# Feed-forward and conformer layers by token chunk, with the depthwise convolution on VectorE

## The chip, the cores and the metric

The kernel runs on one core of a Trainium2 chip. The metric is the time of one execution in device microseconds (us), median of several runs. The time before the change is 2825.17 us, median of 3 runs (2824.15 to 2827.24).

## What is computed

One inference step of a two-layer decoder for 1024 prompt tokens and 8 sample tokens, 1032 in all, width 1024, float32. Layer 0 is a mixer (differential attention beside a gated DeltaNet) and a SwiGLU feed-forward; layer 1 is a conformer convolution module and a second feed-forward. Each has a residual add and an RMSNorm ahead of it. The change touches the part from the first feed-forward on. Cut to that part:

```python
def swiglu(x, wg, wu, wd):                      # 1024 -> 2816 -> 1024
    return (jax.nn.silu(x @ wg) * (x @ wu)) @ wd

def conformer_conv(xn, buf, w_pw1, b_pw1, w_dw, b_dw, ln_g, ln_b, w_pw2, b_pw2):
    a, gate = jnp.split(xn @ w_pw1 + b_pw1, 2, axis=-1)      # pointwise, 1024 -> 2048
    h = a * jax.nn.sigmoid(gate)
    x_ext = jnp.concatenate([buf.astype(h.dtype), h], axis=1)
    buf_new = x_ext[:, -(CONV_W - 1):]
    h = causal_dwconv(x_ext, w_dw) + b_dw                    # 31 taps per channel, along the tokens
    h = jax.nn.silu(layer_norm(h, ln_g, ln_b))
    return h @ w_pw2 + b_pw2, buf_new                        # pointwise, 1024 -> 1024

x = x + swiglu(rms_norm(x, norm_ffn[0]), ...)                # layer 0
x = x + conformer_conv(rms_norm(x, norm_mix[1]), ...)        # layer 1
x = x + swiglu(rms_norm(x, norm_ffn[1]), ...)
y = rms_norm(x, norm_final)
```

## The kernel before

Activations lie transposed: channels on the 128 partitions in 8 tiles (`KD`), the 1032 token columns (`TT`) along the free axis, in three chunks of 344 (`NCH`, `CH`). Each engine's instruction order is written out by hand, one function per engine and stage (`pe_rest`, `act_rest`, `dve_rest`, `sp_rest`, `pool_rest` call them in order), and semaphores tie them together. PSUM has 8 banks; six of them take the results of matmul jobs in rotation, two the sums of the norms.

**Feed-forward.** `ffn_pe` runs 11 rounds. A round takes six weight units (128 x 1024 each: two tiles of gate columns, two of up columns, two rows of the down matrix). Each unit is loaded once per layer into one of three raw buffers (`ffn_sp`, queue of SyncE), rounded to a high part `wh` on ScalarE (L2762) and its rest `wl` subtracted on GpSimd (L2832); a product is then three matmuls on split operands, high x high, high x low, low x high (`cut_products`, L2711 to L2713). A round has 12 up jobs of 24 matmuls (two tiles x three chunks x gate and up) and 24 down jobs of 6, 432 matmuls in all, each of 344 columns. ScalarE applies silu (L2768); VectorE multiplies gate and up (L2850), copies to the high part `hh` (L2852), subtracts the low part `hl` (L2853) and adds each down job to the residual (L2858), whose other input is in PSUM.

**Conformer.** `conf_pe` runs pointwise 1 as plain float32 products (L3041), 8 output tiles x 3 chunks x gate and value, then part of the last tile's taps as matmuls with diagonal weights (L3026), the LayerNorm means (L3055) and the first chunk's variance (L3071) as products with a matrix of ones, and pointwise 2 (L364, through `job`), whose second half goes together with the next norm (`bridge_pe`, `bridge_dve`, `bridge_act`). A float32 product of 344 columns stands in the trace as two records of one line. The depthwise convolution of a channel tile is shared out: 19 of 31 taps on VectorE (`conv`, L3222 and L3224), which keeps its sum in PSUM (`acc`), and 12 as a product on ScalarE (L3128) and an add on GpSimd (L2988). VectorE joins the two sums (L3229). A tap of VectorE reads one operand from SBUF and one from PSUM:

```python
def acc(n):
    return bank[:, 4 + 2 * (n % 2):6 + 2 * (n % 2), :]
step(dve.scalar_tensor_tensor(acc(n), src, w, acc(n), ALU.mult, ALU.add))
```

**Norms.** ScalarE squares (L289), VectorE folds the squares (L303), TensorE sums over channels (`norm_mm`, L316), ScalarE takes the root (L323, L325), VectorE scales (L330, `norm_apply`). For the feed-forward the scaled columns are split too (L2821, L2826).

**Around it.** `out_pe`, `out_act`, `out_dve` are the mixer's output projection ahead of the first feed-forward (L2399, the squares L1731, and 32 scalings of the sample state L2499). `final_pe` and its companions are the last norm, 9 x 8 transposes (L3305), copies to rows and the stores.

Of the kernel before, what the change touches and what calls it, by code (L numbers as in the profile page):

```python
# [169 lines left out]
def build(nc, a, o):  # L170

    with ExitStack() as ctx:
# [21 lines left out]
        ones = sb("ones", [P, P])  # L194
        triu = sb("triu", [P, P])
# [10 lines left out]
        pages = sb("pages", [1, P], I32)  # L206
        aw = sb("aw", [P, B, PG, H])
# [2100 lines left out]
        def add_out(dve, g, i, j, bias=None):  # L2308

            g.wait_full(dve, i, j)  # L2310
            n, c = 4 * i + j % 4, j // 4
            d = x[:, n, chunk(c)]
            if bias is None:
                dve.tensor_tensor(d, d, bank[:, j % 6, 0:CH], ALU.add).then_inc(g.free[j % 2], 1)
            else:
                dve.scalar_tensor_tensor(d, bank[:, j % 6, 0:CH], vcol(bias, n), d, ALU.add, ALU.add).then_inc(g.free[j % 2], 1)
        vecf = vec[:].rearrange("p k v -> p (k v)")

        def out_jobs(pe, g, i, c, slabs, xin, ready=None):

            for s in slabs:
                if c == 0:
                    wait_slab(pe, i, s)
                job(pe, g, i, 4 * c + s, [(s, KD)], lambda k, j: xin[:, k, chunk(c)], ready)

        def bridge_pe(pe, g, f, xin):

            for c in range(NCH):
                out_jobs(pe, g, 1, c, (0, 1), xin)
                if c == 2:  # L2330
                    norm_mm(pe, f.nn, 1)
                out_jobs(pe, g, 1, c, (2, 3), xin)
                if c == 1:
                    norm_mm(pe, f.nn, 0)
            w_rounds[1] += g.rounds

        def bridge_dve(dve, g, f, bias=None):

            for j in range(4, g.per):
                add_out(dve, g, 0, j, bias)  # L2340
            for j in range(4):
                add_out(dve, g, 1, j, bias)
            norm_add(dve, f.nn, 0)
            for j in range(4, 8):
                add_out(dve, g, 1, j, bias)
            norm_apply(dve, f.nn, 0, x, x_scaled, V_FFN0 + f.layer)
            norm_add(dve, f.nn, 1)
            add_out(dve, g, 1, 8, bias)
            stream_low(dve, f, 0)
            add_out(dve, g, 1, 9, bias)  # L2350
            norm_apply(dve, f.nn, 1, x, x_scaled, V_FFN0 + f.layer)
            add_out(dve, g, 1, 10, bias)
            stream_low(dve, f, 1)
            add_out(dve, g, 1, 11, bias)
            norm_add(dve, f.nn, 2)
            norm_apply(dve, f.nn, 2, x, x_scaled, V_FFN0 + f.layer)
            stream_low(dve, f, 2)

        def bridge_act(act, g, f, cut):

            def ready(c, m):
                j = 4 * c + 2 * m % 4
                for par in range(2):
                    g.wait_pair(act, m // 2, j, par)

            g.wait_full(act, 0, 0)
            act.wait_ge(misc_out, 16 * STORES)
            cut(0)
            cut(1)
            act.preload_act_table_set(LN_EXP)  # L2370
            norm_squares(act, f.nn, 0, x, ready)
            norm_root(act, f.nn, 0)
            norm_squares(act, f.nn, 1, x, ready)
            stream_high(act, f, 0)
            norm_root(act, f.nn, 1)
            stream_high(act, f, 1)
            norm_squares(act, f.nn, 2, x, ready)
            norm_root(act, f.nn, 2)
            stream_high(act, f, 2)
# [98 lines left out]
        def out_act(act, f, cut):  # L2478
# [18 lines left out]
            for j in range(4):  # L2497
# [7 lines left out]
            for q in range(2 * H, 3 * H):  # L2505
                on_root(act, q, ON_BANK[q])
# [13 lines left out]
            norm_root(act, f.nn, 2)  # L2520
            stream_high(act, f, 2)

        def out_dve(dve, step):
# [116 lines left out]
            norm_apply(dve, f0.nn, 2, x, x_scaled, V_FFN0)  # L2640
            stream_low(dve, f0, 2)


        class Ffn:
            UP, ROUND = 12, 12 + KD * NCH

            def __init__(self, layer, nn):
                self.layer, self.nn = layer, nn
                self.gemm = self.down = Gemm(g_sems, KF // 2, (self.ROUND - 1,) * 4)
                self.loads0 = layer * 6 * (KF // 2)  # L2650
                self.units0 = ATT_UNITS + self.loads0
                self.x0 = NCH + 2 * NCH * layer
                self.hid0 = layer * 6 * (KF // 2)

        HID = KD * TT
        SPL = HID + 4 * TT
        C1 = KD * (GL + TT)
# [58 lines left out]
        def ffn_pe(pe, f, nxt):  # L2716
# [37 lines left out]
            with pe.Fori(1, g.rounds - 1) as i:  # L2754
                body(i)
# [733 lines left out]
```

## Time and profile before

| | us |
|---|---|
| median of 3 runs | 2825.17 |
| time of the profiled execution | 2825.29 |
| its span in the trace | 2823.4 |
| output projection up to the first feed-forward matmul | until 915 |
| feed-forward of layer 0 | 915 to 1667 |
| conformer | 1667 to 2052 |
| feed-forward of layer 1 | 2052 to 2805 |
| last norm and stores | 2805 to 2823.4 |

How to read the rows further down. The page's first part gives each engine's busy time and instruction count (PE is TensorE's matmuls, PEld its weight loads, DVE VectorE, ACT ScalarE, POOL GpSimd). The stage table has per stretch its length, then busy time and count of each engine, the clock granted to TensorE as a share of 2.4 GHz, the DMA share and GB/s. A row of the groups by line has the line, engine, operation, output <- inputs, shapes, count, then busy time and the mean ns of one; neighbouring matmuls overlap, so that for them busy time divided by count is the step from one to the next, and the mean is not. A row of the timeline has start, duration, engine, line, operation, and in brackets the idle time before it with what ended it; x8 is eight instructions merged, from the first start to the last end. A row of the chain has start, duration, what. A row of DMA issues ends with the median us from issue to landing.

### The profile page before, as it was taken

Reading aid. Unit: us, or ns where it says so; the run is one execution under the profiler, and the core shown is the slowest. Engines: PE = TensorE matmul, PEld = TensorE weight load, DVE = VectorE, ACT = ScalarE, POOL = GpSimd, SP = SyncE. Lnnn points to the kernel's source line nnn. Section 1 sums busy time; section 2 is a strip of 40 time slices with the busy share of each in tenths; the row PEclk is TensorE's granted clock in tenths of the full one; section 3 lists DMA queues with packets and bytes.
Section 4 is the critical chain, followed back from the end, with each engine's and each line's share of the span. In section 5 each row is a group of like instructions: output and inputs, shape, how many; then the busy total and the mean of one; then the engine's idle time right before and its main releaser. Section 6 shows DMA issues by size and latency. Waiting matters only on the chain.

```text
span 2823.4 us, 41855 instructions
## 1 busy us (share of the span) xinstructions
PE 2756.2 (98%) x15649; PEld 2418.3 (86%) x15649; DVE 1421.5 (50%) x2692; ACT 859.2 (30%) x1500; POOL 674.3 (24%) x333
## 2 busy tenths in 40 slices
PE   7989999999989999999999999999999999999998
PEld 5876666689866999999999986665699999999998
DVE  4227778889956523223223258997353322322325
ACT  2227749744432211111111134555221111111113
POOL 0200025510001322222222107991022222222220
PEclk9999999999999999999999999999999999999999
DMA  4220067534672111111111111110121111111101
GB/s 165 77 87 8 16 198 220 179 99 142 177 247 75 60 49 53 47 45 45 45 45 45 38 30 45 37 38 3 45 83 45 45 45 52 52 45 45 45 23 61
DMA packets 211508, 204.42 MB, mean 72 GB/s; under 512 B 10477, under 2 KB 165714, under 8 KB 211116
## 3 DMA queue, kind: packets, MB, share of 16 engines
q1 hardware_dynamic: 200014, 186.27, 21.7%
q0 software_dynamic: 2992, 12.26, 1.4%
q10 hardware_dynamic: 8390, 4.40, 0.6%
q8 instruction: 70, 1.15, 0.2%
q14 instruction: 42, 0.34, 0.0%
HBM read 187.59 MB, written 17.14 MB: 73 GB/s over the span
## 4 chain that ended last, share of the span: by engine, by line
PE 62%; POOL 7%; DVE 2%; ACT 1%; DMA 1%; issue 1%; SPq 0%; POOLq 0%; DVEq 0%; ACTq 0%
PE bank L2711 17%; PE bank L2712 17%; PE bank L2713 17%; POOL big L2988 6%; PE bank L364 3%; PE bank L2399 3%; PE bank L3041 1%; DMA res_b<-park 1%; PE bank L316 1%; POOL big L2994 1%; DVE tmp L303 1%; DVE res_b L2858 0%; ACT big L2499 0%; DVE big L330 0%; DVE res_a L330 0%
## 5 line engine op out<-in xcount | busy, mean ns | idle before, releaser
L2711 PE MATMUL bank<-xh,wh 128*128 128x344 f32 x2112 | 675.3, 320 | 0.0
L2713 PE MATMUL bank<-xh,wl 128*128 128x344 f32 x2112 | 673.9, 319 | 0.0
L2712 PE MATMUL bank<-xl,wh 128*128 128x344 f32 x2112 | 673.5, 319 | 0.0
L2832 POOL TENSOR_TENSOR wl<-wring,wh 128x1024 fp32r<-128x1024 f32 x128 | 317.1, 2498 | 1111.5 <-ACT wh L2762 1111.4
L2850 DVE TENSOR_TENSOR tmp<-bank,tmp 128x344 f32<-128x344 f32 x132 | 68.1, 516 | 779.6 <-PE bank L2713 773.6
L2711 PEld LDWEIGHTS bank<-xh,wh 128*128 128x128 f32 x2112 | 397.4, 188 | 0.4
L2713 PEld LDWEIGHTS bank<-xh,wl 128*128 128x128 f32 x2112 | 396.8, 188 | 0.0
L2712 PEld LDWEIGHTS bank<-xl,wh 128*128 128x128 f32 x2112 | 396.0, 188 | 0.4
L2858 DVE TENSOR_TENSOR res_b<-res_b,bank 128x344 f32<-128x344 f32 x528 | 268.1, 512 | 200.0 <-PE bank L2713 199.7
L2711 PE MATMUL bank<-hh,wh 128*128 128x344 f32 x1056 | 339.2, 321 | 0.0
L2712 PE MATMUL bank<-hl,wh 128*128 128x344 f32 x1056 | 337.9, 320 | 0.0
L2713 PE MATMUL bank<-hh,wl 128*128 128x344 f32 x1056 | 336.4, 319 | 0.0
L2762 ACT ACTIVATE wh<-wring 128x1024 fp32r<-128x1024 f32 x128 | 128.7, 1052 | 550.0 <-PE bank L2713 539.7
L2768 ACT ACTIVATE tmp<-bank 128x344 f32<-128x344 f32 x132 | 60.1, 458 | 672.7 <-PE bank L2713 669.1
L3041 PE MATMUL bank<-res_a,wring 128*128 128x344 f32 x768 | 222.6, 452 | 0.0
L3041 PEld LDWEIGHTS bank<-res_a,wring 128*128 128x128 f32 x768 | 145.8, 190 | 75.8
L2988 POOL TENSOR_TENSOR big<-big 128x1024 f32<-128x1024 f32 x77 | 182.0, 2364 | 77.0 <-ACT big L3128 63.6
L2711 PEld LDWEIGHTS bank<-hh,wh 128*128 128x128 f32 x1056 | 198.9, 188 | 0.4
L2713 PEld LDWEIGHTS bank<-hh,wl 128*128 128x128 f32 x1056 | 198.4, 188 | 0.0
L2712 PEld LDWEIGHTS bank<-hl,wh 128*128 128x128 f32 x1056 | 198.0, 187 | 0.4
L1198 PE MATMUL bank<-res_b,wring 128*128 128x344 f32 x576 | 173.1, 456 | 0.0
L3224 DVE SCALAR_TENSOR_TENSOR bank<-big,vec,bank 128x1024 f32<-128x1024 f32 x126 | 162.4, 1289 | 3.9
(436 smaller groups left out, 3707.5 us busy)
## 6 DMA issues: line engine op xcount, KB each, us to landing
big<-in_cache_attn_k SPq DMA_DIRECT2D x128, 256.0 KB, 3.0
big<-in_cache_attn_v SPq DMA_DIRECT2D x128, 256.0 KB, 2.9
wring<-in_ffn_w_down SPq DMA_DIRECT2D x44, 512.0 KB, 3.3
wring<-in_ffn_w_gate SPq DMA_DIRECT2D x42, 512.0 KB, 3.9
wring<-in_ffn_w_up SPq DMA_DIRECT2D x42, 512.0 KB, 3.9
wring<-in_conv_w_pw SPq DMA_DIRECT2D x24, 512.0 KB, 4.0
wring<-in_w_in SPq DMA_DIRECT2D x20, 512.0 KB, 4.1
park<-res_a SPq DMA_DIRECT2D x1, 4128.0 KB, 11.2
```

The costliest lines, as they stand in the source:

```text
L364: mm = pe.matmul(bank[:, j % 6, 0:CH], wring[:, s, kk, :], rhs(k, j), start=(k == 0), stop=(k == total - 1))
L1198: mm = pe.matmul(bank[:, J % 4, 0:CH], wring[:, n % 4, k, :], res_b[:, k, chunk(c)], start=(k == 0), stop=(k == KD - 1))
L2399: mm = pe.matmul(bank[:, J % 4, 0:CH], w[:, k, :], mix[:, k, chunk(c)], start=(k == 0), stop=(k == KD - 1))
L2711: pe.matmul(bank_out, h, mh, start=(n == 0), stop=False)
L2712: pe.matmul(bank_out, h, ml, start=False, stop=False)
L2713: mm = pe.matmul(bank_out, l, mh, start=False, stop=(n == len(terms) - 1))
L2762: act.activation(wh[u][:, :], raw_w[u % WQ] if raw is None else raw, ACT.Copy).then_inc(wh_done, 1)
L2832: pool.tensor_tensor(wl[u][:, :], raw, wh[u][:, :].bitcast(F32), ALU.subtract).then_inc(w_cut, 1)
L2858: dve.tensor_tensor(x[:, n, chunk(c)], x[:, n, chunk(c)], bank[:, j % 6, 0:CH], ALU.add).then_inc(g.free[j % 2], 1)
L2988: step(pool.tensor_tensor(wacc[:, n % 2, :], wacc[:, n % 2, :], wprod[:, (n * (NPOOL - 1) + q - 1) % 2, :], ALU.add))
L3041: mm = pe.matmul(bank[:, pw1_bank(t, c, u), 0:CH], wring[:, 2 * t + u, k, :], xn[:, k, chunk(c)], start=(k == 0), stop=(k == KD - 1))
L3224: step(dve.scalar_tensor_tensor(acc(n), src, w, acc(n), ALU.mult, ALU.add))
```

## The change

From the first feed-forward on, everything runs by chunk of 344 tokens in six passes: three over the feed-forward of layer 0 (p = 0, 1, 2, one chunk each), three over that of layer 1 (p = 3, 4, 5). A pass has 11 iterations (`RO`) of 12 jobs: 4 up jobs of 24 matmuls, with the 8 down jobs of the iteration before between them, 144 matmuls in all. Every pass streams all weights of its layer again. Between the passes stand pointwise 1 and 2 of a chunk: pw1(0) after pass 1, pw2(0) and pw1(1) after pass 2, pw2(1) and pw1(2) after pass 3, pw2(2) inside pass 4. Their products are made of split operands like the feed-forward's, 24 matmuls a job, each weight unit cut on ScalarE and GpSimd and loaded once for each chunk.

The convolution of chunk c runs on VectorE alone, all 31 taps of 8 tiles (248 instructions of 344 columns), written out between the feed-forward's instructions of pass 2 + c (`begin`, `middle`, `end` take a number of taps each) and between the jobs of pw1. It reads `glu` in SBUF and keeps its sum in `x_scaled`, SBUF as well. The sums for the LayerNorm mean go to GpSimd (`mean_sum`, 7 adds of 344 columns a chunk) and TensorE sums `msum` once a chunk; the diagonal taps are gone. Also: `out_act` takes the last four heads' squares ahead of the 32 scalings and moves the third chunk's root and high part into pass 0; in pass 5 the first 5 of 8 row blocks of the result are transposed, copied and stored between the iterations, by ScalarE's queue.

```diff
+        hh = rounded("hh", "aw", 0, [P, 2, CH])
+        hl = rounded("hl", "aw", 2 * CH, [P, 2, CH])
+        glu = flat(HID, KD, GC)
...
+        def late_sp(sp):
...
+            def load(s, src, i=0):
+                sp.wait_ge(w_cut, lin(i, 6, ATT_UNITS + s - WQ + 1))
+                load_columns(s, raw_w[s % WQ], src)
...
+            def up(p, i, t):
...
+                for u in range(2):
...
+                    columns_job(pe, off(p, i) + o, uoff(p, i) + uo, SLOT[p], halves_cut(pe, 4 if LAYER[p] else 0, p % 3) if fresh else None)
+
+            def down(p, i, o=2):
+                pe.wait_ge(hid_cut, lin(i, 2, 2 * RO * p + 2))
+                wait_unit(pe, p, i, o + 1)
...
+            def body(p, i):
+                up(p, i, 0)
+                down(p, i)
+                up(p, i, 1)
+
+            def pw1(c):
+                for x in range(2 * KD):
...
+                    columns_job(pe, J, s, PW1_SLOT, halves_cut(pe, 1, c) if x == 0 else None)
...
+            def begin(p, i, taps=0):
+                conv(taps)
+                mult(p, i, 0, 0)
+
+            def middle(p, i, taps=0):
+                for n in range(KD):
+                    add(p, i, n)
+                    conv(taps)
+                split(p, i, 0, 0)
+
+            def end(p, i, taps=0):
+                conv(taps)
+                mult(p, i, 1, 10)
+                split(p, i, 1, 10)
...
+            def conv(count):
+
+                for r in range(min(count, NTAPS - tap[1])):
...
+                    d = x_scaled[:, k, CONV_SLOT[c] * CH:CONV_SLOT[c] * CH + w]
+                    src, col = glu[:, k, q:q + w], vec[:, k, V_WDW + q:V_WDW + q + 1]
...
+                        step.lagged(dve.scalar_tensor_tensor(d, src, col, d, ALU.mult, ALU.add))
...
+                    elif n and n < KD - 1:
+                        glu_read(n, c)
+                        conv(min(10, 2 * CW * ((n + 1) // 2) - tap[1]))
...
+            for p, c in ((2, 0), (3, 1)):
+                body(p, 0, 9, 1, 8)
...
+                for i in (5, 6, 7):
+                    body(p, i, 9, 1, 9)
+                conv_norm(p, c, 8)
+                pw2(c)
+                pw1(c + 1)
+
+            for i in range(7):
+                body(4, i, 9, 1, 9)
+            conv_norm(4, 2, 7)
+            pw2(2)
...
-            for j in range(4):
+            def decay(j):
...
-            s_act.wait(act, "row_copied", 1)
+
             for q in range(2 * H, 3 * H):
                 on_square(act, q)
+            decay(0)
+            on_root(act, 2 * H, ON_BANK[2 * H])
             norm_squares(act, f.nn, 0, x, ready)
```

`conv_norm` is three iterations with the LayerNorm of the chunk between their parts: centre and fold the squares in the first, scale in the second, a plain third. Iterations 1, 3 and 4 of passes 2 and 3 have 21, 17 and 20 taps and, in place of the others, a fold of squares, a norm's scaling and the low part of a split.

## Rows read from the trace of the kernel before

**Rows 1.** The page, busy time of each engine.

```profile
PE 2756.2 (98%) x15649; PEld 2418.3 (86%) x15649; DVE 1421.5 (50%) x2692; ACT 859.2 (30%) x1500; POOL 674.3 (24%) x333
```

**Rows 2.** Stage table: feed-forward 0 and conformer.

```profile
915.00:1667.00 752.00, 751.23 (x4766) 749.27 (x4765) 249.04 (x487) 111.94 (x153) 159.66 (x66) 1.00 0.15 45
1667.00:2052.00 385.00, 379.80 (x1308) 245.18 (x1306) 288.38 (x324) 175.51 (x216) 203.04 (x93) 1.00 0.13 36
```

**Rows 3.** Groups by line, TensorE, in the conformer (1667 to 2052 us).

```profile
L3041 PE MATMUL bank<-res_a,wring 128*128 128x344 f32 x768 | 222.6, 452 | 0.0
L364 PE MATMUL bank<-big,wring 128*128 128x344 f32 x384 | 112.2, 452 | 0.0
L3055 PE MATMUL bank<-big,ones 128*128 128x344 f32 x48 | 14.8, 454 | 1.7 <-DVE big L3264 1.7
L3026 PE MATMUL bank<-big,probs 128*128 128x512 f32 x32 | 14.1, 594 | 1.2 <-DVE big L3212 1.2
...
L3026 PE MATMUL bank<-big,aw 128*128 128x512 f32 x12 | 5.5, 592 | 0.0
```

**Rows 4.** Timeline, VectorE's multiply, the same place of two successive feed-forward rounds.

```profile
1128.22 0.52 DVE L2850 TENSOR_TENSOR tmp<-bank,tmp 128x344 f32<-128x344 f32 x1 [7.11 <-PE bank L2713]
...
1196.12 0.52 DVE L2850 TENSOR_TENSOR tmp<-bank,tmp 128x344 f32<-128x344 f32 x1 [7.11 <-PE bank L2713]
```

**Rows 5.** Groups by line in feed-forward 0 (915 to 1667 us).

```profile
L2858 DVE TENSOR_TENSOR res_b<-res_b,bank 128x344 f32<-128x344 f32 x263 | 133.5, 512 | 100.0 <-PE bank L2713 99.9
...
L2762 ACT ACTIVATE wh<-wring 128x1024 fp32r<-128x1024 f32 x64 | 64.4, 1052 | 275.0 <-PE bank L2713 269.9 <-DMA wring<-in_ffn_w_gate 2.1 <-DMA wring<-in_ffn_w_down 1.9
```

**Rows 6.** DMA issues of the page.

```profile
wring<-in_ffn_w_gate SPq DMA_DIRECT2D x42, 512.0 KB, 3.9
```

**Rows 7.** Timeline, GpSimd, six weight cuts back to back.

```profile
931.86 15.58 POOL L2832 TENSOR_TENSOR wl<-wring,wh 128x1024 fp32r<-128x1024 f32 x6 [26.23 <-ACT wh L2762]
```

**Rows 8.** Timeline, VectorE, beside those cuts and just after them.

```profile
937.36 2.62 DVE L2853 TENSOR_TENSOR hl<-tmp,hh 128x344 fp32r<-128x344 f32 x1
...
942.48 2.67 DVE L2853 TENSOR_TENSOR hl<-tmp,hh 128x344 fp32r<-128x344 f32 x1
...
945.60 2.03 DVE L2852 CAST hh<-tmp 128x344 fp32r<-128x344 f32 x1
...
948.64 0.34 DVE L2852 CAST hh<-tmp 128x344 fp32r<-128x344 f32 x1
949.02 0.52 DVE L2853 TENSOR_TENSOR hl<-tmp,hh 128x344 fp32r<-128x344 f32 x1
```

**Rows 9.** Timeline, VectorE, four scalar_tensor_tensor each, from the mixer.

```profile
706.59 1.13 DVE L1378 SCALAR_TENSOR_TENSOR tmp<-big,aw,tmp 128x128 f32<-128x128 f32 x4
...
708.62 1.76 DVE L1378 SCALAR_TENSOR_TENSOR tmp<-big,aw,tmp 128x128 f32<-128x128 f32 x4
```

**Rows 10.** Timeline, GpSimd, at the second of them.

```profile
708.17 1.27 POOL L1659 TENSOR_TENSOR wring<-big,rstd 128x512 f32<-128x512 f32 x1 [15.32 <-ACT rstd L2032]
```

**Rows 11.** Timeline in the convolution, VectorE's taps and one of GpSimd's adds.

```profile
1754.05 9.23 DVE L3224 SCALAR_TENSOR_TENSOR bank<-big,vec,bank 128x1024 f32<-128x1024 f32 x7
1754.12 2.36 POOL L2988 TENSOR_TENSOR big<-big 128x1024 f32<-128x1024 f32 x1 [0.18 <-POOL big L2988]
```

**Rows 12.** Timeline, VectorE, the scaling of a norm, GpSimd idle.

```profile
893.63 3.99 DVE L330 SCALAR_TENSOR_TENSOR big<-res_b,vec,rstd 128x344 f32<-128x344 f32 x8 [1.65 <-ACT rstd L325]
```

**Rows 13.** Timeline, TensorE, output projection.

```profile
838.23 1.52 PE L1737 MATMUL bank<-wring,ones 128*128 128x344 f32 x2 [4.67 <-ACT wring L1731]
...
846.19 4.79 PE L2399 MATMUL bank<-res_a,wring 128*128 128x344 f32 x16
```

**Rows 14.** Timeline and stage table, TensorE after an idle stretch.

```profile
800.26 7.17 PE L2399 MATMUL bank<-res_a,big 128*128 128x344 f32 x16 [4.20 <-DVE res_b L2529]
...
800.20:807.30 7.10, 7.04 (x17) 4.39 (x18) 6.63 (x22) 0.00 (x0) 0.00 (x0) 0.67 0.40 139
```

**Rows 15.** Chain of waits, its last matmuls.

```profile
2814.08 3.70 PE bank L3305 x32
```

More of the change, by code:

```diff
@@ L2305, in chunk_dve @@
                     page_column_in(dve, SAMPLE_AT[k], 2 * ((k + 1) % 2))
[L2308 to L2316, printed above, removed]
@@ L2317, in build @@
-        vecf = vec[:].rearrange("p k v -> p (k v)")
[L2319 to L2335, printed above, removed]
@@ new lines, in build, with lin, late, off @@
+        NJOBS, NUNITS = JOB[6] + KD, UNIT[6] + 2
+        full, free = g_sems["full"], g_sems["free"]
+        FIRST_JOB = g_sems["jobs"]
+        def lin(i, per, c):
+            return i * per + c
+        def late(p, i):
+            return KD if p == 4 and isinstance(i, int) and i == RO - 1 else 0
+        def off(p, i):
+            return JOB[p] + late(p, i)
+        def uoff(p, i):
+            return UNIT[p] + late(p, i)
+        def job_bank(J):
+            return bank[:, (J - FIRST_JOB) % 6, 0:CH]
@@ new lines, in conv, with conv_rest, glu_job @@
+                    tap[1] += 1
+                    if tap[1] % (2 * CW) == 0:
+                        step.settle()
+                        dve.sem_inc(pair_conv, 1)
+            def conv_rest(c):
+                conv(NTAPS)
+                assert tap == [c, NTAPS]
+            def glu_job(c, n):
+                J = PW1_JOB[c] + 2 * n + 1
+                dve.wait_ge(full, J + 1)
+                dve.wait_ge(free[0], J // 2 + 4)
+                dve.scalar_tensor_tensor(glu[:, n, HIST:GC], job_bank(J), vcol(V_BA, n), gates_tmp[:, n % 2, :], ALU.add, ALU.mult).then_inc(free[1], 1)
@@ new lines, in pw2, with conv_columns, centre @@
+            def pw2(c):
+                for n in range(KD):
+                    J = PW2_JOB[c] + n
+                    dve.wait_ge(full, J + 1)
+                    d = x[:, n, chunk(c)]
+                    dve.scalar_tensor_tensor(d, job_bank(J), vcol(V_BPW2, n), d, ALU.add, ALU.add).then_inc(free[J % 2], 1)
+            def conv_columns(c):
+                return x_scaled[:, :, chunk(CONV_SLOT[c])]
+            def centre(c):
+                d = conv_columns(c)
+                dve.wait_ge(mu_in, c + 1)
+                for k in range(KD):
+                    dve.tensor_tensor(d[:, k, :], d[:, k, :], rstd[:, c, :], ALU.subtract).then_inc(centred, 1)
@@ new lines, in late_dve @@
+            begin(0, 3)
+            middle(0, 3)
+            stream_low(dve, f0, 2)
+            end(0, 3)
+            with dve.Fori(4, 9) as i:
+                step.enter(i - 4, 2)
+                body(0, i)
+            step.leave(5)
+            begin(0, 9)
+            middle(0, 9)
+            history()
+            end(0, 9)
+            body(0, 10)
+            body(1, 0)
+            begin(1, 1)
+            middle(1, 1)
+            sums(dve, 2, 0)
+            end(1, 1)
+            body(1, 2)
@@ new lines, in late_dve @@
+            begin(5, 4)
+            middle(5, 4)
+            for k in range(KD):
+                last = dve.scalar_tensor_tensor(x_scaled[:, k, CH:CH + Y_OLD], x[:, k, 2 * CH - Y_OLD:2 * CH], vcol(V_FIN, k),
+                                                rstd[:, 1, CH - Y_OLD:CH], ALU.mult, ALU.mult)
+            step(last)
+            end(5, 4)
+            with dve.Fori(5, RO - 1) as i:
+                step.enter(i - 5, 2)
+                body(5, i)
+            step.leave(RO - 6)
+            body(5, 10)
```

1367 lines of the change are left out of this document (747 added, 620 removed).

## The prediction, made before the changed kernel ran

> **What bounds the kernel now.** First the busy times: TensorE is busy 98% of the span, no other engine over 50% [rows 1]. Then the stage table, to see whether that holds in the part that changes. It does: the first feed-forward 751 of 752 us, the conformer 380 of 385, at the full clock [rows 2]. So up to here the time is TensorE's work, and two questions remain: how much of it the change takes away, and whether another engine becomes the bound once three token chunks are no longer done per weight load. The second is asked of the groups and of the timeline of VectorE and GpSimd together, because the convolution of a chunk now lies on the one and three times the weight cuts on the other.
>
> **TensorE's sum.** The feed-forward keeps its matmuls. A round is 67.90 us (1128.22 to 1196.12) for 432 of them [rows 4], 0.157 us each.
> - Pointwise products: 576 float32 products, two records each, cost 222.6 + 112.2 = 334.8 us by busy time [rows 3], or 0.290 a record. Split they are 1728 x 0.157 = 271.6: -63.
> - Diagonal taps, 44 records: 14.1 + 5.5 = 19.6 [rows 3]: -19.
> - Means, 48 records of 0.29 become 6: 13.9 to 1.7: -12. The first chunk's variance, 16 records to 4: -3.
> - Idle between the conformer's steps, 385 - 380 = 5 [rows 2]: -5.
> - Output projection: TensorE waits 4.67 us for squares that stand behind the scalings [rows 13]; now they go first: -4.5.
> - Tail: 32 transposes of the last rows cost 3.7 us on the chain [rows 15] and go in step with the scaling now: -4.5; the 40 transposes of the first rows move into pass 5, on TensorE: +4.5.
> - 66 iterations for 22 rounds: I allow 0.1 us for each further loop end, which no row has by itself, +5, and +1 for weights that come late at the start (units 2 and 3 are wanted after two jobs, 7.5 us, not after six).
> Sum -100.5. The sum stands against the profiled execution, 2825.3 us (span 2823.4 and 1.9 around it); the median of the runs is 0.1 under that. If nothing but TensorE counted, the time would be **2724.8**.
>
> **Loads.** An iteration is 144 matmuls, 67.9 / 3 = 22.6 us, and takes six units of 0.5 MB: 139 GB/s for 45, a DMA share of 0.15 [rows 2] grown to about 0.45. A load lands in 3.9 us [rows 6], and its buffer comes round every three units: 3.9 + ScalarE's 1.05 [rows 5] and GpSimd's 2.36 [rows 11], 7.3 us, where 11.3 are there. Each cut is six units ahead of its use. I put nothing on the path; what hides it is this margin, and it would be gone only if a load took over 7.9 us.
>
> **VectorE and GpSimd.** VectorE per iteration, by itself: 8 adds of 0.51 [rows 5], whose last 0.08 us overlap what follows (my estimate), two multiplies of 0.52 [rows 4], two copies of 0.34 and two subtractions of 0.52 [rows 8]: about 6.2 us. A tap is a scalar_tensor_tensor over 344 columns, SBUF on both inputs, as the norm's scaling: 3.99 us for eight, a step of 0.49 [rows 12]. With 25 taps: 6.2 + 12.2 = 18.4 us, less than 22.6. GpSimd by itself: six cuts took 15.58 us with VectorE between them [rows 7]; alone I take 2.36 each, its add of the same 1024 columns [rows 11], 14.2 us. So each alone fits under TensorE. Together they don't:
> - While GpSimd cuts back to back from 931.86 to 947.44 [rows 7], VectorE's subtraction takes 2.62 and 2.67 us in place of 0.52, its copy 2.03 in place of 0.34; that copy ends at 947.63, 0.19 us after the last cut [rows 8]. An operation of VectorE that starts during a cut waits for the cut's end.
> - The same for a scalar_tensor_tensor with two SBUF inputs: four of them take 1.76 us for 1.13 [rows 9], 0.63 more, where a GpSimd add runs from 708.17 to 709.43 [rows 10] and they start at 708.62: the first runs from 709.4.
> - It does not hold with an operand in PSUM: seven taps of the convolution before take 1.32 us each beside GpSimd's adds [rows 11], and the add to the residual keeps its 0.51 [rows 5]. That is how the kernel before keeps its taps clear of GpSimd, and the change puts the sum of the taps into SBUF.
>
> [...]
>
> **The iteration with taps.** VectorE works in order, so a cut that comes while taps are due costs it 2.36 less what it can do meanwhile. That is the fixed part of a tap, 0.15 us (estimated: 128 columns step at 0.28 [rows 9], 344 at 0.49 [rows 12], so 344 columns of reading are 0.34), and, in the middle, an add of 0.43. Between taps alone 2.2 us, in the middle 1.8; I take 2.0, as the taps stand about half and half by time. Six cuts: 12.1 us. VectorE's iteration is then 18.4 + 12.1 = 30.5 with 25 taps, 31.0 with 26, against 22.6. What is late: `split` of the iteration, and with it `hid_cut`, for which the next down jobs wait on TensorE; and behind the taps the adds and multiplies that give the banks back. TensorE runs at VectorE's pace.
> - Iterations 0 to 7 of passes 2 and 3 and 0 to 6 of pass 4, 23 of them (those with fewer taps have a norm's scaling, a fold or a low part instead, about as long): 23 x 8.2 = +189.
> - pw1: for each of six output tiles glu 0.5 + 10 taps 4.9 + two cuts 4.4 = 9.8 us against 48 x 0.157 = 7.5. +13.6 a chunk, of which the last tile, without taps, gives back 1.6: +36 for three.
> - The first iteration of each LayerNorm: centre and fold, priced like 14 taps, with 7 left over: 26 us, +10 for three. The second: about 22.6, nothing.
> - The mean's adds, 7 of some 0.9 us (from 2.36 for 1024 columns), two thirds on VectorE's path: +12.
> - After the last full iteration the down jobs start right at the split and not 6 us behind it: -6 a chunk, -18.
> Sum +229. **2724.8 + 229 = 2954 us**, rounded; against the median the same.
>
> **Bounds of the unknown.** No row has a convolution beside cuts in this density. From below: the two engines share only the reads, 6 x 2.36 + 25 x 0.34 + 1.1 for copies and subtractions = 23.8 us an iteration (+27), and pw1 at 10 x 0.34 + 4.7 = 8.1 (+11): 2763. From above: every cut costs its whole 2.36, iteration 32.6 (+230), pw1 10.1 (+47), the rest +35: 3037. VectorE's order is fixed and adds can hide at most one per cut, so the value is near the upper end.
>
> **Rivals.**
> 1. *The lock does not bind* (chance 0.06): taps slip between cuts without loss, for instance because cuts fall where VectorE waits anyway. TensorE stays the bound, **2725**. For it: VectorE alone has 4 us free per iteration and the weights are 15 us ahead, so a late cut is harmless. Against it: VectorE, not GpSimd, is the one that loses, and it has 18.4 of 22.6 us to do.
> 2. *The port is all that counts* (0.08): 23.8 to 26.5 us an iteration, **2763 to 2825**. This ends faster than before. It decides from about 100 us over 26 iterations' worth of taps, 3.9 each: an iteration under 26.5 us is faster, over it slower. Against it: it needs adds, multiplies and the gaps between taps to lie under cuts, nearly all.
> 3. *TensorE's clock falls* (0.07): with 23 of 31 us busy and waits of about 4 us before the down jobs, the granted clock may drop. After 4.2 us idle, 16 matmuls took 7.17 us for 4.79, at a granted 0.67 [rows 13, 14]. Once or twice an iteration that is 2.4 to 4.8 us, covered by TensorE's 8 us of slack. If it stays at 1.2 GHz (344 / 1.2 = 0.287 us a matmul) an iteration is 41 us: +18.7 x 23, **up to 3150** in all.
> 4. *The ring of loads binds* (0.03): at over 7.9 us a load all 66 iterations stretch; at 9 us an iteration is 2 x 12.4 = 24.8, under VectorE's in the passes with taps, 43 others +2.2: **3050**.
>
> **How the numbers follow.** My forecast, VectorE in order behind the cuts, has 0.76. Its own range is 2890 to 3037 (an iteration of 28 to 32.6). The range given, 2860 to 3045, leaves out 1, most of 2 and part of 3. About 0.2% is what a measurement of this kernel can tell from no change. Faster: rival 1, rival 2 and a trifle of the forecast, 0.14. Within 0.2%: 0.01. Slower: 0.85.
>
> **What the changed profile would show.** Right: in the passes with taps the starts of two iterations lie 30 to 31 us apart, against 22.7 in passes 0, 1 and 5; taps that start during a cut last up to 2.8 us; their mean is about 1 us, not some 0.55; VectorE is busy over 95% there and TensorE has waits on `hid_cut` and banks; GpSimd's cuts come to 2.4 to 2.8 us. The pointwise products run at 0.157 a matmul, and the early chunks' passes have no gap. Wrong: taps at some 0.55 beside cuts, and iterations of 22.7 us throughout (rival 1); iterations of 24 to 26 (2); a granted clock near 0.5 there (3); waits of ScalarE's cuts on DMA (4).

## The result, and the profile of the changed kernel

The changed kernel takes 3028.59 us (median of 4 runs, 3024.85 to 3034.65) against 2824.66 us (4 runs, 2823.5 to 2827.24): ratio 1.0728, 95% interval 1.0715 to 1.0741. It is slower by 204 us. The forecast was 2954 in a range of 2860 to 3045.

Busy time of each engine, from the page (compare [rows 1]): TensorE has fallen from 98% to 91%, and VectorE has doubled.

```profile
span 3023.0 us, 45171 instructions
PE 2743.8 (91%) x16127; PEld 2522.3 (83%) x16127; DVE 2113.8 (70%) x3293; ACT 1143.6 (38%) x1771; POOL 1370.9 (45%) x601
```

The stage table (busy us and count of PE, PEld, DVE, ACT, POOL, then granted clock, DMA share, GB/s) of 260 us with taps of the convolution, then of everything from the first feed-forward on:

```profile
1480.00:1740.00 260.00, 203.64 (x1167) 199.86 (x1166) 256.88 (x318) 67.32 (x78) 134.40 (x55) 0.88 0.33 98
...
900.00:3000.00 2100.00, 1873.11 (x11330) 1848.13 (x11328) 1481.99 (x1902) 685.40 (x799) 1217.70 (x491) 0.94 0.39 118
```

In the first, VectorE works 257 of 260 us and TensorE 204: the bound has changed engines, though GpSimd works only half the time and the loads (98 GB/s) are easy. Why VectorE is that full is in the groups by line, here with shapes apart for the first two. Most of it is the taps, 0.57 us each where GpSimd is idle:

```profile
L3358 DVE SCALAR_TENSOR_TENSOR big<-big,vec 128x344 f32<-128x344 f32 x480 | 410.8, 907 | 0.4
L3358 DVE SCALAR_TENSOR_TENSOR big<-big,vec 128x336 f32<-128x336 f32 x240 | 206.0, 913 | 0.1
...
L3315 DVE TENSOR_TENSOR hl<-gates_tmp,hh 128x344 fp32r<-128x344 f32 x132 | 148.2, 1123 | 4.5
L3314 DVE CAST hh<-gates_tmp 128x344 fp32r<-128x344 f32 x132 | 117.6, 891 | 2.3
```

The extra time sits in single instructions. In the timeline (start, duration, engine, line), GpSimd cuts two units (first row), and beside them one subtraction and one tap of VectorE take 2.6 and 2.7 us; the tap after the cuts takes 0.57:

```profile
1577.38 5.18 POOL L3249 TENSOR_TENSOR wl<-wring,wh 128x1024 fp32r<-128x1024 f32 x2
...
1577.65 2.63 DVE L3315 TENSOR_TENSOR hl<-gates_tmp,hh 128x344 fp32r<-128x344 f32 x1
1580.20 2.73 DVE L3358 SCALAR_TENSOR_TENSOR big<-big,vec 128x344 f32<-128x344 f32 x1
1583.08 0.83 DVE L3356 TENSOR_SCALAR big<-big,vec 128x344 f32<-128x344 f32 x2
1583.82 0.57 DVE L3358 SCALAR_TENSOR_TENSOR big<-big,vec 128x344 f32<-128x344 f32 x1
```

The second multiply of two successive iterations, 32.4 us apart (1588.44 to 1620.88), where TensorE needs 22.6:

```profile
1588.44 0.50 DVE L3310 TENSOR_TENSOR gates_tmp<-bank,gates_tmp 128x344 f32<-128x344 f32 x1
...
1620.88 0.50 DVE L3310 TENSOR_TENSOR gates_tmp<-bank,gates_tmp 128x344 f32<-128x344 f32 x1
```

TensorE's waits from 900 us on (total, times, longest) come to 226 us in these four; the first is the low part `hl`, which stands behind everything that VectorE is late with:

```profile
PE bank L2815 <- DVE hl L3315: 164.5, 28, 8.8
PE bank L2815 <- DVE gates_tmp L3310: 27.3, 8, 5.9
PE bank L2703 <- DVE tmp L2696: 18.4, 5, 6.5
PE bank L2815 <- DVE big L3372: 15.4, 6, 3.3
```

### The profile page after: what moved, and what is told of

The parts are those of the page before. It is cut to its first block and busy times, and to the rows that moved or that the text cites. A ratio compares the mean times of both kernels' runs of the same rounds, so it can differ in the third digit from the quotient of the medians.

```text
span 3023.0 us, 45171 instructions
## 1 busy us (share of the span) xinstructions
PE 2743.8 (91%) x16127; PEld 2522.3 (83%) x16127; DVE 2113.8 (70%) x3293; ACT 1143.6 (38%) x1771; POOL 1370.9 (45%) x601
## 5 line engine op out<-in xcount | busy, mean ns | idle before, releaser
L3249 POOL TENSOR_TENSOR wl<-wring,wh 128x1024 fp32r<-128x1024 f32 x466 | 1194.8, 2582 | 836.3 <-ACT wh L2997 835.1
L2815 PE MATMUL bank<-xh,wh 128*128 128x344 f32 x2688 | 863.3, 321 | 0.7 <-DVE res_b L3322 0.7
L2817 PE MATMUL bank<-xh,wl 128*128 128x344 f32 x2688 | 859.0, 320 | 0.0
L2816 PE MATMUL bank<-xl,wh 128*128 128x344 f32 x2688 | 857.6, 319 | 0.0
L2997 ACT ACTIVATE wh<-wring 128x1024 fp32r<-128x1024 f32 x466 | 483.1, 1055 | 975.9 <-PE bank L2817 834.2
L3358 DVE SCALAR_TENSOR_TENSOR big<-big,vec 128x344 f32<-128x344 f32 (+1 forms) x720 | 616.9, 909 | 0.5
L2815 PE MATMUL bank<-hh,wh 128*128 128x344 f32 x1056 | 375.5, 356 | 207.7 <-DVE hl L3315 164.5
L2815 PEld LDWEIGHTS bank<-xh,wh 128*128 128x128 f32 x2688 | 506.4, 188 | 2.6 <-issue 1.2
L1200 PEld LDWEIGHTS bank<-res_b,wring 128*128 128x128 f32 x576 | 109.2, 190 | 57.5 <-issue 1.6
L3315 DVE TENSOR_TENSOR hl<-gates_tmp,hh 128x344 fp32r<-128x344 f32 x132 | 148.2, 1123 | 4.5
L3314 DVE CAST hh<-gates_tmp 128x344 fp32r<-128x344 f32 x132 | 117.6, 891 | 2.3
```

Source lines behind the costliest of these rows:

```text
L1200: mm = pe.matmul(bank[:, J % 4, 0:CH], wring[:, n % 4, k, :], res_b[:, k, chunk(c)], start=(k == 0), stop=(k == KD - 1))
L2815: pe.matmul(bank_out, h, mh, start=(n == 0), stop=False)
L2816: pe.matmul(bank_out, h, ml, start=False, stop=False)
L2817: mm = pe.matmul(bank_out, l, mh, start=False, stop=(n == len(terms) - 1))
L2997: act.activation(wh[s % 6][:, :], raw_w[s % WQ] if where is None else where, ACT.Copy).then_inc(wh_done, 1)
L3249: pool.tensor_tensor(wl[s % 6][:, :], raw_w[s % WQ] if raw is None else raw, wh[s % 6][:, :].bitcast(F32), ALU.subtract).then_inc(w_cut, 1)
```

## The experiments

What had to be told apart: whether the 204 us come from VectorE's lock with GpSimd's weight cuts, and if so how much through the taps and how much through the other operations with two SBUF inputs; and whether the length of a cut matters or only how much cutting there is. All of them start from the changed kernel.

**1. The taps' sum in PSUM.** Two PSUM banks hold the running sum, so that a tap has one SBUF input; the matmul jobs rotate over four banks instead of six and wait for the release that belongs to that.

```diff
-            return bank[:, (J - FIRST_JOB) % 6, 0:CH]
+            return bank[:, (J - FIRST_JOB) % 4, 0:CH]
...
-                        step.lagged(dve.scalar_tensor_tensor(d, src, col, d, ALU.mult, ALU.add))
+                        held = bank[:, 4 + v, 0:w]
+                        step.lagged(dve.scalar_tensor_tensor(held if q < CW - 1 else d, src, col, held, ALU.mult, ALU.add))
```

> The changed kernel with the sum of the taps in PSUM (two banks kept for it, so the matmul jobs rotate over four banks and not six); each tap but the last of a channel then has one SBUF input. Lock theory: a tap steps at about 0.5 us whatever GpSimd does, VectorE's iteration with taps is 6.2 + 12.5 us plus what copies, subtractions and norms lose, the iterations of passes 2 to 4 go from 31 to 32 us to about 22.7, and the time is about 2790 us (2760 to 2830), less than the 2825 of before. Rival 'clock': with TensorE no longer waiting it would rise too, so this run alone does not tell it apart. Rival 'VectorE simply has too much work, or four banks are too few': iterations stay over 26 us, time over 2880.

Measured: 2828.62 us (12 runs), ratio to the kernel before 1.0017 (1.0009 to 1.0026). Not slower than before by more than a trifle, but 39 us above what I expected, and at the upper edge of its range. A tap is 0.57 us now (its group by line):

```profile
L3359 DVE SCALAR_TENSOR_TENSOR bank<-big,vec,bank 128x344 f32<-128x344 f32 (+1 forms) x696 | 355.2, 569 | 0.5
```

TensorE's waits for VectorE in this kernel, from 900 us on:

```profile
PE bank L2815 <- DVE hl L3315: 35.6, 10, 4.8
PE bank L2815 <- DVE gates_tmp L3310: 21.3, 8, 5.3
PE bank L2703 <- DVE tmp L2696: 18.4, 5, 6.5
```

So 200 us of time went with one operand's place (the edit also takes two banks from the jobs, which was not tried alone), and waits of 75 us stay, though the taps no longer meet the cuts. The time is still 4 us above the kernel before: the work saved on TensorE has not arrived yet.

**2. Two of 31 taps.** The 29 taps between the first and the last are left out.

```diff
-                    if q == 0:
+                    if 0 < q < CW - 1:
+                        pass
+                    elif q == 0:
```

> The changed kernel with only the first and the last of the 31 taps of each channel (part of the convolution is left out). Every load, weight cut, product and norm stays. Lock theory: iterations of passes 2 to 4 at 22.7 us; what is left over the 2725 of TensorE's sum is what norms, splits and centring lose behind weight cuts, 40 to 60 us: about 2780 us (2755 to 2810). Rival 'streaming the weights three times or the chunk order is what costs': 2900 or more.

Measured: 2779.62 us (one run). 3028.6 - 2779.6 = 249 us is the price of the taps.

**3. Narrow cuts.** GpSimd's subtraction covers 128 of the 1024 columns from the seventh unit on; the rest of the low parts is left out. Every instruction and wait is kept.

```diff
-                pool.tensor_tensor(wl[s % 6][:, :], raw_w[s % WQ] if raw is None else raw, wh[s % 6][:, :].bitcast(F32), ALU.subtract).then_inc(w_cut, 1)
+                w = D if isinstance(j, int) and j == 0 and s < 6 else 128
+                pool.tensor_tensor(wl[s % 6][:, 0:w], (raw_w[s % WQ] if raw is None else raw)[:, 0:w], wh[s % 6][:, 0:w].bitcast(F32), ALU.subtract).then_inc(w_cut, 1)
```

> The changed kernel, all taps, but GpSimd's subtraction for the low part of a weight unit covers 128 of its 1024 columns from the seventh unit on (most low parts are left out or stale). The number of GpSimd instructions, waits and loads stays, their time goes from 2.4 to about 0.45 us. Lock theory: taps about 0.55 us, iterations 22.7 us throughout, about 2735 us (2715 to 2765). Rival 'VectorE has too much work by itself': iterations in passes 2 to 4 stay over 26 us and the time over 2850.

Measured: 2721.14 us (4 runs), ratio 0.9636 (0.9622 to 0.965). The stage table of this kernel:

```profile
900.00:2700.00 1800.00, 1793.94 (x11354) 1784.14 (x11353) 980.28 (x1906) 687.96 (x801) 303.59 (x491) 1.00 0.46 138
```

The down jobs' products on `hh` (groups by line from 900 us on), in the changed kernel and then in this one; the idle time before them is 207.7 against 2.7 us:

```profile
L2815 PE MATMUL bank<-hh,wh 128*128 128x344 f32 x1041 | 370.7, 356 | 207.7 <-DVE hl L3315 164.5 <-DVE gates_tmp L3310 27.3 <-DVE big L3372 15.4
```
```profile
L2815 PE MATMUL bank<-hh,wh 128*128 128x344 f32 x1056 | 338.9, 321 | 2.7 <-DVE hl L3316 1.5 <-DVE gates_tmp L3311 0.8 <-DVE res_b L3323 0.4
```

TensorE is busy 1794 of 1800 us with all 31 taps on VectorE. The cuts' width is all that differs, and it is worth 3028.6 - 2721.1 = 307 us. Of these, 249 go when the taps are taken out and 2779.6 - 2721.1 = 58 stay for the rest. That split is one of the changed kernel, with the taps left out first: where the taps stay and only their sum moves to PSUM, experiment 1 still lies 2828.6 - 2721.1 = 107 us above this one. The other operations cost more when VectorE has the taps to do as well; how much of the 107 comes from having four banks was not tried. Nor do the loads bind: 138 GB/s here.

**4. 17 of 31 taps.** As in experiment 2, with `15 < q < CW - 1` left out.

> The changed kernel with 17 of the 31 taps of each channel (14 are left out, all from the later part of each channel pair). Lock theory: while taps run an iteration is as long as in the changed kernel (31 us), the rest of the pass 22.7; or, as the taps come to an end sooner in each chunk, about 14/31 of what e2 saves is saved: about 2890 us (2850 to 2930). Rival 'the loss has a threshold, the last few taps make it': 2800 or less.

Measured: 2891.66 us (one run), 137 less than with all taps for 14 of 29 taken away; half would be 120. The price goes about with the number of taps, a little steeper at the full count. That VectorE's spare time is used up first is my reading, from two single runs.

**5 and 6. Cuts in four pieces**, with the sum in PSUM (5) and in SBUF as in the changed kernel (6).

```diff
+                for r in range(4):
+                    part = slice(r * D // 4, (r + 1) * D // 4)
+                    last = pool.tensor_tensor(wl[s % 6][:, part], (raw_w[s % WQ] if raw is None else raw)[:, part], wh[s % 6][:, part].bitcast(F32), ALU.subtract)
+                last.then_inc(w_cut, 1)
```

> The taps' sum in PSUM as in the first experiment, and GpSimd's low-part subtraction of every weight issued as four of 256 columns instead of one of 1024, nothing left out. Theory (VectorE's operations with two SBUF inputs start only between GpSimd's subtractions, so what one of them waits goes with the length of one subtraction): the scalings by the norm, the centring and the splits that stood behind a cut of 2.58 us stand behind one of some 0.65 us plus a fixed part, so about three quarters of the 58 us that they cost go: 2825 - 43 = about 2780 us, range 2750 to 2805. Rival (the two engines share the port by time, and the length of a cut does not matter, only how much of it there is): no change from the first experiment, 2820 to 2835 us, or slower by the fixed cost of three more instructions per cut.

> The changed kernel with each of GpSimd's low-part subtractions in four pieces of 256 columns and nothing else altered, so that the taps still have their sum in SBUF. Theory (after each subtraction one operation of VectorE gets in, whatever the subtraction's length): the 90 taps' operations of an iteration find up to four times as many gaps, a tap waits about 0.65 us where it waited 2.58 us once in several; what is left is the fixed part. Most of the 249 us that the taps cost then go, and some of the 58 us: 2780 to 2880 us. Rival (what counts is GpSimd's total time on the port, 13 to 15 us of 22.6 in an iteration, which the pieces do not reduce): the taps still wait that long in sum and it stays within 2990 to 3060 us.

Measured: experiment 5, 2774.25 us, ratio 0.9812 (0.9794 to 0.983): faster than the kernel before, and 54 under experiment 1. Experiment 6, 2912.48 us, ratio 1.0314 (1.0298 to 1.033): 116 under the changed kernel, but between the two expectations; my theory of the taps was wrong there. The taps have not become faster, by their group in experiment 6:

```profile
L3361 DVE SCALAR_TENSOR_TENSOR big<-big,vec 128x344 f32<-128x344 f32 (+1 forms) x720 | 619.2, 911 | 0.5
```

The timeline of the same kernel shows why:

```profile
1603.65 2.99 DVE L3361 SCALAR_TENSOR_TENSOR big<-big,vec 128x344 f32<-128x344 f32 x3
...
1603.32 3.93 POOL L3251 TENSOR_TENSOR wl<-wring,wh 128x256 fp32r<-128x256 f32 x4
```

Tap and piece take turns: three taps in 2.99 us beside four pieces in 3.93, each about 1.0. Four short waits weigh as much as one long one. What became shorter is the longest wait of some single operations: `hl` fell from 1.12 to 0.73 us on the mean, and a scaling by a norm takes at most 1.07 us where it took up to 2.76. The copy to `hh` went the other way, from 0.89 to 1.68 us on the mean, three times over 19 us (experiments 10 to 12 are about that). Most iterations with taps took 27 to 30 us. Which of the shorter waits gave the 116 us was not tried.

**7, 8, 9. The second half's product in PSUM**, with the taps' sum in PSUM and the cut in 4, 8 and 1 pieces.

```diff
-                mult(p, i, 1, 10)
-                split(p, i, 1, 10)
+                wait_job(dve, p, i, 11)
+                wait_job_read(dve, p, i, 10)
+                b = job_bank(off(p, i) + 11)
+                step(dve.tensor_tensor(b, b, gates_tmp[:, 1, :], ALU.mult))
+                step(dve.tensor_copy(hh[:, 1, :], b))
+                step(dve.tensor_tensor(hl[:, 1, :], b, hh[:, 1, :].bitcast(F32), ALU.subtract))
```

> As the kernel with quarter cuts and the taps' sum in PSUM, and the product of the second half's gate and value is left in the PSUM bank of its job, so that the subtraction for its low part has one SBUF input and one PSUM input. Theory (one SBUF input is enough to be free of GpSimd's subtractions): one of the two low parts of an iteration no longer waits, at some 66 iterations by about 0.3 us on the path in the iterations where VectorE is late: 5 to 15 us under the kernel with quarter cuts. Rival (TensorE is the bound in most iterations there and the bank is held longer, so its next job waits for it): the same within 5 us, or up to 20 us slower.

> The kernel of the seventh experiment (the taps' sum and the product of the second half in PSUM) with each of GpSimd's subtractions in eight pieces of 128 columns instead of four of 256. Theory that a VectorE operation waits for the end of the piece that is running: the pieces get shorter again, the scalings by the norm still wait some 0.2 us less each, and of the 26 us that are left above the kernel with narrow cuts (2747 against 2721) a third to a half goes: 2733 to 2745 us. Rival: the pieces now cost GpSimd more in fixed parts than they give (256 columns already took 0.79 us with neighbours, where a quarter of 2.58 is 0.65), VectorE meets a cut at every operation, and the copy that splits the first half waits still longer (its mean went from 0.89 to 1.2 to 1.8 us with quarter cuts): 2745 to 2790 us.

> The kernel of the seventh experiment with GpSimd's subtractions whole again (1024 columns), so that it differs from the first experiment only by the product of the second half in PSUM. If the two edits work on separate waits, it gains over the first experiment (2829) what it gained with quarter cuts (27 us): about 2800 us, range 2785 to 2815. If the length of the cuts is what costs, and the waits merely move to the next operation with two SBUF inputs, it stays at 2818 to 2830 us.

Measured: four pieces 2747.11 us, ratio 0.9724 (0.9711 to 0.9738), 27 under experiment 5 where I expected 5 to 15; whole cuts 2799.47, ratio 0.9916 (0.9899 to 0.9932), 29 under experiment 1. The two edits add up. The edit frees the second half's copy as well as its subtraction: out of PSUM neither took more than 0.52 us. Eight pieces: 2793.35, ratio 0.989 (0.9874 to 0.9907), 46 slower than four, 3 above the rival's range. GpSimd's group in the two kernels, four pieces first:

```profile
L3251 POOL TENSOR_TENSOR wl<-wring,wh 128x256 fp32r<-128x256 f32 x1864 | 1394.4, 787 | 394.1 <-ACT wh L2997 393.6
```
```profile
L3251 POOL TENSOR_TENSOR wl<-wring,wh 128x128 fp32r<-128x128 f32 x3728 | 1648.7, 487 | 194.0 <-ACT wh L2997 193.8
```

1649 us of cuts for 1394 is what 1864 further instructions cost GpSimd, and its idle time is halved. But the time of the kernel goes with something else, a few very long waits. The low part `xl` of the norm's output (duration ns min/median/max), four pieces and then eight:

```profile
L2729 DVE TENSOR_TENSOR xl<-big,xh x24: 1578/2128/2168, 874.7 to 2450.3; 128x1376 fp32r<-128x1376 f32 x24
```
```profile
L2729 DVE TENSOR_TENSOR xl<-big,xh x24: 1577/1844/12176, 872.1 to 2502.6; 128x1376 fp32r<-128x1376 f32 x24
```

The median is shorter with eight pieces and the longest six times as long. With eight pieces six VectorE operations took 5 to 15 us: three of these `xl` (12.0 to 12.2), copies of 15.15 and 12.35 and a fold of 5.17. They stand in passes 0, 2, 3 and 4, which took 14, 20, 12 and 14 us more than with four pieces (from one pass's first second-half multiply to the next one's). Passes 1 and 5 have none and took the same within 0.4 us. The very first of these multiplies comes 8 us earlier with eight pieces, where experiment 7 has a long copy. Experiments 10 to 12 ask what these waits are.

**10 and 11. The copy as an operation with two SBUF inputs.** In experiment 7 four copies to `hh` took 9.45, 15.94, 15.95 and 15.94 us.

```diff
-                step(dve.tensor_copy(hh[:, t, :], gates_tmp[:, t, :]))
+                step(dve.tensor_tensor(hh[:, t, :], gates_tmp[:, t, :], gates_tmp[:, t, :], ALU.max))
```

> The kernel of the seventh experiment (quarter cuts, the taps' sum and the second half's product in PSUM), and the copy that makes the high part of the first half is written as the maximum of the product with itself, so that it is an operation with two SBUF inputs. There the copy, 0.34 us alone, took 9.45 us once and 15.95 us three times: it began with GpSimd's pieces running one behind the other and ended only after the last of them, while subtractions with two SBUF inputs took turns with the pieces. Theory (a copy with one SBUF input and an SBUF output gets in only when GpSimd's stream has a gap, a two-input operation after one piece): the four long ones become under 1 us each, the three iterations of 30 us at the end of passes 2 to 4 shrink to 23 to 25 us, and the time falls to 2722 to 2735 us. Rival (the copy only shows a stretch in which VectorE is held up anyway, and the next operation takes the wait over): 2743 to 2750 us as before.

> The kernel of the fifth experiment (quarter cuts and the taps' sum in PSUM, both products in SBUF) with the same edit of the copy, for both halves. Its copies took 1.82 us on the mean, 28 of 132 of them 4.5 us or more, the longest 19.4. Theory: all become about 0.5 to 0.9 us; five or six of the long ones lay on the path (2774 against about 2745 with the second half's product in PSUM), so the time falls by 20 to 40 us, to 2735 to 2755 us. Rival (the split of the second half costs by its subtraction and not by its copy): it stays at 2765 to 2777 us.

Measured: 2749.88 us, ratio 0.9742 (0.9729 to 0.9756), and 2772.95, ratio 0.9826 (0.9811 to 0.9841): both as without the edit. The form is not the cause, and my theory fell. The timeline of experiment 10 shows what the operation waits for (VectorE, then one of GpSimd's pieces at each end of the wait, then ScalarE):

```profile
1716.31 0.51 DVE L3325 TENSOR_TENSOR res_b<-res_b,bank 128x344 f32<-128x344 f32 x1 [0.42 <-PE bank L2817]
1716.74 16.11 DVE L3317 TENSOR_TENSOR hh<-gates_tmp 128x344 fp32r<-128x344 f32 x1
1732.88 0.94 DVE L3318 TENSOR_TENSOR hl<-gates_tmp,hh 128x344 fp32r<-128x344 f32 x1
...
1717.71 0.74 POOL L3251 TENSOR_TENSOR wl<-wring,wh 128x256 fp32r<-128x256 f32 x1
...
1732.52 0.94 POOL L3251 TENSOR_TENSOR wl<-wring,wh 128x256 fp32r<-128x256 f32 x1
...
1731.38 1.06 ACT L2997 ACTIVATE wh<-wring 128x1024 fp32r<-128x1024 f32 x1 [2.39 <-PE bank L2817]
```

During those 16 us GpSimd starts a piece every 0.70 us. ScalarE's high part for the next unit is ready only at 1732.44 (1731.38 + 1.06), so GpSimd's next piece starts 0.09 us late, and VectorE gets in. After that the two take turns again (both at 0.94).

**12. A gap in GpSimd's stream.** Experiment 7, and GpSimd waits for its own last piece before it takes the next unit.

```diff
                 last.then_inc(w_cut, 1)
+                pool.wait_ge(w_cut, lin(j, 6, ATT_UNITS + s + 1))
```

> The kernel of the seventh experiment, and GpSimd waits for the semaphore of its own last piece before it goes on to the next weight unit, so that its stream of pieces has a gap after every fourth one. In the tenth experiment the first operation with SBUF operands after a run of adds with a PSUM input stood 16.1 us, in either form, and ended where GpSimd first waited for ScalarE. Theory (that operation gets in at the first gap of GpSimd's stream): it waits one unit at most, under 3.5 us in place of 16, the iterations of 30 us at the end of passes 2 to 4 lose about 7 us each, and the time falls from 2747 to 2720 to 2735 us. Rival (the wait is for something else than a gap, or a gap this short is not enough): still some 16 us for the long ones, and the time stays at 2743 to 2755 us, the fixed cost of the waits added.

Measured: 2739.14 us, ratio 0.9705 (0.9692 to 0.9718), 8 under experiment 7 and 4 over the top of the range that I gave; the rival's range is missed by as much. The copy by its line (duration ns min/median/max), experiment 7 and then 12:

```profile
L3317 DVE CAST hh<-gates_tmp x66: 330/333/15946, 924.0 to 2715.6; 128x344 fp32r<-128x344 f32 x66
```
```profile
L3318 DVE CAST hh<-gates_tmp x66: 330/334/1053, 920.9 to 2702.8; 128x344 fp32r<-128x344 f32 x66
```

The mechanism held, the longest copy is 1.05 us. What it is worth is another matter. The gain of 8 us is small against the comparison, as the two ratios' intervals overlap a little. And it does not come from the three copies of 16 us. The second multiplies of the last two iterations of pass 2 and of the first of pass 3, experiment 7 and then 12:

```profile
1703.76 0.53 DVE L3342 TENSOR_TENSOR bank<-bank,gates_tmp 128x344 f32<-128x344 f32 x1 [1.06 <-ACT gates_tmp L3008]
...
1733.79 0.51 DVE L3342 TENSOR_TENSOR bank<-bank,gates_tmp 128x344 f32<-128x344 f32 x1
...
1838.93 0.52 DVE L3342 TENSOR_TENSOR bank<-bank,gates_tmp 128x344 f32<-128x344 f32 x1 [1.10 <-issue]
```
```profile
1694.50 0.53 DVE L3343 TENSOR_TENSOR bank<-bank,gates_tmp 128x344 f32<-128x344 f32 x1 [1.07 <-ACT gates_tmp L3008]
...
1714.81 0.53 DVE L3343 TENSOR_TENSOR bank<-bank,gates_tmp 128x344 f32<-128x344 f32 x1 [5.23 <-PE bank L2817]
...
1829.05 0.53 DVE L3343 TENSOR_TENSOR bank<-bank,gates_tmp 128x344 f32<-128x344 f32 x1 [1.10 <-issue]
```

The iteration fell from 30.0 to 20.3 us, and the stretch after it grew from 105.1 to 114.2: together 0.6 us less. TensorE was busy 135.5 of 136 us from 1703 to 1839 us in experiment 7: it had the products of the next stage to do while the copy stood. The ends of passes 3 and 4 add up in the same way, so my 7 us for each of the three were wrong. Of the 12.8 us between the two profiles, 10 are there at the first iteration's second multiply of pass 0 (934.3 and 924.1 us), just after the one copy of 9.45 us; 3 of these 10 already stood before the first feed-forward matmul.

## Why the prediction was right, point by point

- **TensorE's sum** (2724.8): experiment 3 gives 2721.1 with the lock all but gone. Its terms were not tried one by one, only their sum is shown. It is about the time that the change would have brought if TensorE alone counted.
- **Loads and ring**: nothing on the path. Right: 0.46 of the DMA engines and 138 GB/s in experiment 3, with TensorE at 1794 of 1800 us. Rival 4 is out.
- **The lock with operands in SBUF, and not in PSUM**: right. Experiment 1 moves one operand and takes 200 us away; experiment 3 narrows the cuts and takes 307. The Trainium skill (SBUF — State Buffer, Who interferes with whom) says that a VectorE instruction with two SBUF inputs contends with a GpSimd instruction that reads SBUF, that one in VectorE's 2-port modes contends as well, and that one with at most one SBUF input, outside these modes, does not. The traces agree: a tap takes 0.91 us on the mean with two SBUF inputs and 0.57 with one in PSUM. The count of inputs alone is not the condition, though: the copy to `hh` has a single SBUF input and took up to 2.56 us for its 0.34 in the changed kernel, and 0.52 at most with its input in PSUM (experiment 7); which mode it ran in no row shows. Rivals 1 and 2 needed iterations of up to 26.5 us; those with taps took 29 to 33.
- **The iteration with taps** (30.5 to 31.0 us, +8.2): by the distance of the second multiplies they take 31.6 on the mean, so +9.0. Of the forecast's +229, the taps were 189 + 36 = 225; measured 249. Short by 24, a tenth. By the distances, about 18 of it lie in the 23 iterations and 9 in pw1, whose first and last glu operation of a chunk stand 68 to 69 us apart, 15 more than with two taps, where 12 were forecast. One part was not in the sum: GpSimd's cut is not 2.36 us but 2.58 on the mean, since it waits too.
- **What the cuts cost outside the taps**: here a term was mis-sized. The forecast put +10 for the LayerNorm, +12 for the mean's adds and -18 for down jobs that follow their split sooner once the taps are done, 4 in all, and in passes 0, 1 and 5 nothing ("22.7 in passes 0, 1 and 5"). Experiments 2 and 3 measure 58, and by the starts of the passes in both, 27 of it arise in passes 0, 1 and 5. The norm's scalings stood eight in a row in those passes, and beside a cut one can take up to 2.75 us in place of 0.57: the iteration with them took 32.3 us in passes 0 and 1 (23.8 with narrow cuts). I had priced the lock in these passes at nothing, though the scaling has the same form as a tap.
- 24 + 54, less 4 for TensorE's sum, are the 75 us between 2954 and 3028.6, but for rounding. That they add up is no further evidence, since experiments 2 and 3 cut the whole into these parts. That the time still fell inside the range is in part luck: its upper end had iterations of 32.6 us, they took 31.6, and the waits that I had not priced used up the 23 us between.
- **Rival 3, the clock**, looks like a part and not a rival. From 900 us on, TensorE is busy 1873 us for 11330 records where experiment 3 needs 1794 for 11354, at 0.94 for 1.00; the products on `hh` take 0.356 us for 0.321. The granted clock lay at 0.88 in the window with taps, so it was at 2.4 GHz for most of it. The two tables show the 79 us. TensorE's waits from 900 us on differ by 221 us (230 against 9), and 221 + 79 = 300 of the 305 us between the two spans. That the 79 add to the time is my reading, and no run changed the clock alone. I had put them under TensorE's slack. In the profiles of experiments 3, 7, 10 and 12, where VectorE is mostly in time, the granted clock over the span is 0.99 or more.

## To carry to other kernels

Before an operation moves from a PSUM accumulator to SBUF, look at what GpSimd does beside it: here the same tap took 0.57 us with its sum in PSUM and 0.91 in SBUF, and 200 us of the whole hung on that (experiment 1). Price every VectorE operation with SBUF operands beside such a stream, not only the ones that the change is about; it is the single late one, whose result TensorE waits for, that costs. If the stream can't go elsewhere, cut it into a few pieces (four gave 54 us, eight only 6), keep the latency-critical product in PSUM (27 us), and let the stream pause once a unit (8 us at most): with the taps' sum in PSUM too, that turned this change from 7.3% slower into 3.0% faster than the kernel before (0.9692 to 0.9718).

## What the runs showed that I had not expected

- **A VectorE operation can be shut out for many GpSimd instructions**, not for one. The first operation with SBUF operands after a run of adds with a PSUM input waited 16.1 us behind some 23 pieces, 19.4 us at the longest in experiment 5, while operations that came when the two took turns waited for one piece. The Trainium skill (SBUF — State Buffer, Who interferes with whom) says that the one to come second is blocked for the whole instruction of the first; the run shows it blocked for 23. It ended where GpSimd itself paused. A pause after every fourth piece brought the copy to 1.05 us. With whole cuts there is no such wait (no copy over 2.6 us in the changed kernel and in experiment 1), so it came with the pieces. What decides which of the two happens is open: the form of the operation does not (experiment 10). Nor does a long wait cost by its length: three of 16 us cost almost nothing (experiment 12), and those of 12 to 15 us in experiment 8 go with nearly all that it lost.
- **Turns go one to one, whatever the length.** A tap and a piece of 256 columns alternate, 1.0 us each, so pieces of a quarter shorten a wait for a norm or a split and make a run of taps no faster. Smaller pieces are no safer: eight cost 46 us against four, and the passes that lost are those with a long wait.
- **Four banks are enough for the jobs.** With the taps' sum in two of TensorE's six banks, experiment 12 still has TensorE busy 1783 of 1800 us (from 900 to 2700).
